# An eight-core HGRN2/GLA block: joined stages, merge behind each block of the second branch, one state step per 128 tokens

**Trace summary.** One profiled execution on the slowest core, in us unless ns is written; L12 is line 12 of the kernel. 1 busy time (PEld: TensorE's weight loads), 2 busy tenths in 40 slices (PEclk: granted clock), 3 DMA queues, 4 the chain that ended last, 5 costly groups with the idle time before them and its releaser, 6 DMA issues.

```text
span 711.4 us, 12588 instructions; the slowest of 8 cores (696.9 to 711.4 us)
## 1 busy us (share of the span) xinstructions
PE 605.3 (85%) x3494; PEld 294.6 (41%) x3560; DVE 402.7 (57%) x847; ACT 353.5 (50%) x833; POOL 266.2 (37%) x272
## 2 busy tenths in 40 slices
PE   1329699898999899999957999999998799999984
PEld 0204345454544344454532444444443344444441
DVE  2424678988877576867760223222223366678766
ACT  3426778887872664665322222222222466666663
POOL 3000026664567434543563222222222443443442
PEclk9959799999999899999977999999999999999998
DMA  8991200930069000000008980000000423424322
GB/s 172 210 227 57 95 2 2 139 43 2 2 86 139 14 2 1 3 1 1 2 1 134 168 143 1 1 1 0 1 1 0 149 99 139 152 87 158 102 97 89
DMA packets 28723, 48.40 MB, mean 68 GB/s; under 512 B 3168, under 2 KB 20720, under 8 KB 28656
## 3 DMA queue, kind: packets, MB, share of 16 engines
q0 software_dynamic: 18144, 18.43, 18.4%
q1 hardware_dynamic: 10512, 29.18, 12.9%
HBM read 57.63 MB, written 8.39 MB: 93 GB/s over the span
## 4 chain that ended last, share of the span: by engine, by line
PE 67%; DMA 10%; ACT 9%; issue 6%; DVE 5%; POOL 2%; DVEq 0%; ACTq 0%; POOLq 0%; SPq 0%
PE bank L432 59%; DMA arena<-w_in 6%; DMA arena<-w_a 2%; ACT arena L918 2%; PE bank L707 2%; PE bank L697 2%; ACT arena L730 2%; PE bank L670 1%; PE bank L681 1%; PE bank L750 1%; ACT L646 1%; ACT arena L646 1%; POOL arena L907 1%; PE bank L652 1%; DMA arena<-x 1%
## 5 line engine op out<-in xcount | busy, mean ns | idle before, releaser
L432 PE MATMUL bank<-arena 128*128 128x512 bf16 x2214 | 520.0, 387 | 49.6 <-DMA arena<-w_in 14.0
L432 PEld LDWEIGHTS bank<-arena 128*128 128x128 bf16 x2280 | 219.1, 99 | 310.9 <-issue 76.1
L725 POOL TENSOR_TENSOR arena<-arena 128x512 bf16<-128x512 f32 (+1 forms) x64 | 58.3, 914 | 148.7 <-DVE arena L719 122.5
L854 DVE TENSOR_TENSOR arena<-arena,bank 128x512 f32<-128x512 f32 x32 | 22.0, 687 | 120.2 <-PE bank L432 118.7
L858 POOL TENSOR_TENSOR arena<-arena 128x512 bf16<-128x512 f32 x32 | 40.5, 1265 | 128.8 <-DVE arena L856 128.6
L850 ACT ACTIVATE arena<-bank 128x512 f32<-128x512 f32 x32 | 19.1, 597 | 110.6 <-POOL arena L858 108.4
L719 DVE SCALAR_TENSOR_TENSOR arena<-arena,bank 128x128 f32<-128x128 f32 x192 | 56.0, 340 | 15.9 <-PE bank L707 14.5
L743 POOL TENSOR_TENSOR arena<-arena 128x512 bf16<-128x512 f32 x32 | 43.2, 1351 | 30.7 <-DVE arena L739 30.4
L730 ACT ACTIVATE arena<-bank 128x128 bf16<-128x128 f32 x128 | 33.7, 278 | 36.7 <-PE bank L697 36.3
L907 POOL TENSOR_TENSOR arena<-arena 128x1024 f32<-128x1024 f32 x16 | 38.8, 2427 | 20.9 <-DVE arena L938 11.5
L736 POOL TENSOR_TENSOR arena<-arena 128x4 f32<-128x4 f32 x32 | 34.6, 1081 | 31.7 <-DVE arena L733 30.1
(11 more groups left out here) (102 smaller groups left out, 721.8 us busy)
## 6 DMA issues: line engine op xcount, KB each, us to landing
arena<-x SPq DMA_DIRECT2D x32, 512.0 KB, 4.6
arena<-w_in POOLq DMA_DIRECT2D x11, 1024.0 KB, 15.3
out<-arena SPq DMA_DIRECT2D x16, 512.0 KB, 2.9
arena<-w_out POOLq DMA_DIRECT2D x2, 1024.0 KB, 29.3
arena<-w_g POOLq DMA_DIRECT2D x2, 1024.0 KB, 39.0
arena<-p SPq DMA_DIRECT2D x16, 128.0 KB, 3.4
arena<-w_a POOLq DMA_DIRECT2D x1, 1024.0 KB, 15.2
arena<-w_b POOLq DMA_DIRECT2D x1, 1024.0 KB, 20.5
```

What stands on the lines that cost most here:

```text
L432: ins = e.matmul(out, lhsT=l, rhs=r, start=(i == 0), stop=(i == n - 1))
L725: P.add("pool", lambda e, ebc=ebc, Sb_nxt=Sb_nxt, T_cur=T_cur: e.tensor_tensor(out=Sb_nxt[:, 0:nblk, :], in0=T_cur[:, 0:nblk, :], in1=ebc, ...
```

**Starting point.**

| what | value |
|---|---|
| time before, median of 3 runs | 710.39 us (709.93 to 710.83) |
| span of the profiled execution, slowest core | 711.4 us |
| spans of the 8 cores in it | 696.9 to 711.4 us |
| TensorE matmul busy | 605.3 us, 85%, 3494 instructions |
| VectorE busy | 402.7 us, 57%, 847 instructions |
| ScalarE busy | 353.5 us, 50%, 833 instructions |
| GpSimd busy | 266.2 us, 37%, 272 instructions |
| TensorE in the chain that ended last | 67% of the span |
| DMA in the chain that ended last | 10% of the span |

**Task.**

```python
def gated_linear_attention_chunked(q, k, v, log_g):   # CHUNK = 64, exact
    def step(state, inp):
        q_, k_, v_, g_ = inp
        b = jnp.cumsum(g_, axis=2)
        o_inter = jnp.einsum('bhcd,bhde->bhce', q_ * jnp.exp(b), state)
        ...                       # decay = exp(b_i - b_j) for j <= i, else 0
        scores = jnp.sum(q_[:, :, :, None, :] * k_[:, :, None, :, :] * decay, axis=-1)
        o_intra = jnp.einsum('bhij,bhje->bhie', scores, v_)
        new_state = exp(b_last) * state + einsum(k_ * exp(b_last - b), v_)
        return new_state, o_inter + o_intra

h = rms_norm(x, norm_pre[i])
qA, fA, iA, gA, qB, kB, vB, gB, aB, zA, zB = jnp.split(h @ w_in[i], split_points, axis=-1)
forget = lb + (1.0 - lb) * sigmoid(fA)                 # branch A, 4 heads of 128 x 128
o_a = gated_linear_attention_chunked(silu(qA) * DK_A ** -0.5, 1.0 - forget, iA, log(forget))
o_a = head_rms_norm(o_a, head_norm_a[i], H_A) * silu(gA)
log_alpha = log_sigmoid(aB @ w_gla_up[i] + b_gla[i]) / 16   # branch B, 4 heads of 64 x 128
o_b = gated_linear_attention_chunked(qB * DK_B ** -0.5, kB, vB, log_alpha)
o_b = head_rms_norm(o_b, head_norm_b[i], H_B) * silu(gB)
y = sigmoid(zA) * (o_a @ w_branch_a[i]) + sigmoid(zB) * (o_b @ w_branch_b[i])
x = x + rms_norm(y @ w_out[i], norm_post[i])
x = x + sigmoid(x @ w_ple_gate[i]) * rms_norm(p[i] @ w_ple[i], norm_ple[i])
```

**Change tried.** The barriers go; each buffer is registered with its address range, and a write waits for the last use of whatever overlaps it. PSUM banks are no longer fixed: the scheduler assigns one from a pool (`PD`: four banks for the dense products, `PG`: three for the tiles, bank 7 for the scores). The loads of w_in at the start go in the order f, q, v, gate. The merge of a block comes behind its branch-B tiles, `Wab` gets its own place and is loaded and scaled by the head norm weights during branch A; the scaling of each `oT` goes. Sigmoids become tanh, and activation tables are loaded where the scheduler places them. Within 128 tokens the log decays are shifted to the middle of the tile, so that one state step serves 128 tokens.

```diff
-    def barrier(self):
-        sinks = set(i for i in range(self.bar_start, len(self.ops)) if i not in self.has_succ)
-        self.pending["pool"] |= sinks
...
+            for h in op.allocs:
+                cand = [b for b in h.pool if b not in bank_last or bank_last[b].left == 0]
+                b = min(cand, key=lambda b: (bank_free.get(b, 0.0), h.pool.index(b)))
+                if b in bank_last:
+                    op.oth |= set(bank_last[b].users) - op.raw
...
+                if op.load is not None:
+                    eng.preload_act_table_set(SET_OF[op.load])
...
+        for g in (1, 0, 2, 3):
+            wa_load(g)
...
+                def sub(e, t3=t3, blk=blk):
+                    tv = t3.rearrange("p (t h j) -> p t h j", h=2, j=64)[:, :, 0, :]
+                    lv = Lb[:, blk, 8 * s + 1:8 * s + 9].rearrange("p (t h) -> p t h", h=2)[:, :, 0:1]
+                    return e.tensor_tensor(out=tv, in0=tv, in1=lv.to_broadcast([128, 4, 64]), op=ALU.subtract)
+                P.add("pool", sub, reads=["L%s%d" % (br, s + 1)], writes=[r3], cost=c_pool(256))
...
+                    P.add("pool", lambda e, blk=blk, t1=t1, Eb=Eb: e.tensor_tensor(
+                        out=qT[:, blk, :], in0=t1, in1=Eb, op=ALU.mult),
...
             def scf(e):
                 for h in range(4):
                     blk = h if isA else h // 2
-                    ins = e.matmul(scp[:, h, :], lhsT=kT[:, blk, tl], rhs=qT[:, h, tl], start=True, stop=True)
+                    e.matmul(scb[0:64, h, :], lhsT=kT[:, blk, ch0], rhs=qT[:, h, tl], start=True, stop=True)
+                    ins = e.matmul(scb[64:128, h, 64:128], lhsT=kT[:, blk, ch1], rhs=qT[:, h, ch1], start=True,
+                                   stop=True)
...
-                for c in range(2):
-                    def ointer(e, cl=cl, pr=pr, c=c, Sb_cur=Sb_cur):
-                            ins = e.matmul(op_[pr, h, :], lhsT=qT[:, h, cl], rhs=Sb_cur[:, blk, :],
-                    def pst(e, pr=pr):
-                            ins = e.matmul(pp[:, blk, :], lhsT=kt[pr, h, :],
-                                           rhs=vbf[pr, h * 128:(h + 1) * 128], start=first, stop=last)
+            def pst(e):
+                        ins = e.matmul(pp[:, h, :], lhsT=kt[:, h, :], rhs=vbf[:, h * 128:(h + 1) * 128], start=True,
+                                       stop=True)
...
+            def of(e):
+                op_ = ho.f().rearrange("p (h c) -> p h c", h=4)
+                for h in range(4):
+                    ins = e.matmul(op_[:, h, :], lhsT=smk[:, h, :], rhs=vbf[:, h * 128:(h + 1) * 128],
+                                   start=(h == 0), stop=(t == 0 and h == 3), skip_group_check=True)
+                if t > 0:
+                    for h in range(4):
+                        blk = h if isA else h // 2
+                        ins = e.matmul(op_[:, h, :], lhsT=qT[:, h, tl], rhs=Sbt[:, blk, :], start=False, stop=(h == 3),
+                                       skip_group_check=True)
...
-                        P.add("dve", lambda e, h=h: e.tensor_scalar(out=oT[:, h, tg_], in0=tpo[:, h, :],
-                                                                    scalar1=hn2[:, h:h + 1], scalar2=None, op0=ALU.mult),
+            P.add("dve", lambda e: e.tensor_copy(out=oT[:, :, tl], in_=hx.b()[:, 0:512].rearrange("p (b c) -> p b c",
...
+        def load_wab():
+            dma(Wab[0], wa_v, "Wab0", writes=["Wab0"], q="pool")
+            dma(Wab[1], wb_v, "Wab1", writes=["Wab1"], q="pool")
+            for i in range(2):
+                for k in range(4):
+                    P.add("dve", lambda e, i=i, k=k: e.tensor_scalar(
+                        out=Wab[i][:, k, :], in0=Wab[i][:, k, :], scalar1=hn2[:, 4 * i + k:4 * i + k + 1], scalar2=None,
...
+        def merge(s):
+            for fb in range(8):
+                hza, hzb, hoa, hob = ps(PD), ps(PD), ps(PD), ps(PD)
...
+                P.add("act", lambda e, ta=ta, h=hza: e.activation(out=ta, in_=h.f(), func=AF.Tanh, scale=0.5),
...
+                P.add("dve", lambda e, ta=ta, h=hoa: e.scalar_tensor_tensor(out=ta, in0=ta, scalar=1.0, in1=h.f(),
+                                                                            op0=ALU.add, op1=ALU.mult),
...
+        load_wb()
+        prep("A", 0)
+        for s in range(NS):
+            if s + 1 < NS:
+                prep("A", s + 1)
+            for tt in range(4):
+                tile("A", 4 * s + tt)
+        load_wab()
+        load_wz()
+        prep("B", 0)
+        for s in range(NS):
+            if s + 1 < NS:
+                prep("B", s + 1)
+            for tt in range(4):
+                tile("B", 4 * s + tt)
+            merge(s)
```

More of the change, by code:

```diff
@@ L22, with __init__, f, b @@
 TSWITCH = 1.3
+SET_OF = {"T": "silu_and_others", "L": "natural_log_exp_and_others"}
+XLAT = 0.15
+SLAT = 0.06
 class Op:
[L25 to L29, removed]
+    __slots__ = ("idx", "eng", "fn", "reads", "writes", "raw", "oth", "need_inc", "dma_key", "dma_cnt", "inc_cnt",
+                 "cost", "lat", "tset", "load", "deps", "prio", "dbytes", "allocs", "uses", "start", "after")
+class PS:
+    __slots__ = ("name", "pool", "bank", "users", "left", "banks")
+    def __init__(self, name, pool, banks):
+        self.name = name
+        self.pool = pool
+        self.banks = banks
+        self.bank = None
+        self.users = []
+        self.left = 0
+    def f(self):
+        return self.banks[self.bank][:]
+    def b(self):
+        return self.banks[self.bank][:].bitcast(BF16)
+def c_mm(n, cols):
+    return n * (cols / 2400.0 + 0.0035 if cols > 256 else 0.083 if cols > 64 else 0.06)
 def c_act(n, naps=0, acc=False):
-    return 0.1 + n / 1100.0 + 0.06 * naps + (0.09 if acc else 0.0)
+    return 0.17 + n / 1200.0 + 0.1 * naps + (0.2 if acc else 0.0)
 def c_dve(n, scan=False):
-    return 0.15 + (2 * n if scan else n) / 960.0
+    return 0.15 + (1.155 if scan else n / 960.0)
 def c_pool(n):
-    return 0.3 + n / 520.0
+    return 0.12 + n / 440.0
 class Prog:
@@ L45, in __init__, with buffer, add @@
         self.dma_counts = {}
[L46 to L62, removed]
+        self.buf_of = {}
+        self.names_of = {}
+        self.meets = {}
+        self.ranges = []
+        self.handles = {}
+    def buffer(self, key, arena, lo, hi, names):
+        self.meets[key] = [k for k, a, l, h in self.ranges if a == arena and l < hi and lo < h]
+        for k in self.meets[key]:
+            self.meets[k].append(key)
+        self.ranges.append((key, arena, lo, hi))
+        self.names_of[key] = list(names)
+        for n in names:
+            self.buf_of[n] = key
+    def add(self, eng, fn, reads=(), writes=(), dma_key=None, cost=0.3, lat=None, tset=None, after=None):
         op = Op()
         op.idx = len(self.ops)
-        op.line = sys._getframe(1).f_lineno if sys._getframe(1).f_code.co_name not in ("dma", "mm_acc") \
-            else sys._getframe(2).f_lineno
         op.eng = eng
@@ L75, in add @@
         op.cost = cost
-        op.lat = cost if lat is None else lat
+        op.lat = (cost + 0.17 if eng == "pe" else cost) if lat is None else lat
         op.tset = tset
+        op.load = None
         op.dbytes = 0
+        op.allocs = []
+        op.uses = []
+        op.after = after
         raw, oth = set(), set()
@@ L83, in add @@
         for w in op.writes:
[L84 to L87, removed]
+            same = [w]
+            if w in self.buf_of:
+                for k in self.meets[self.buf_of[w]]:
+                    same += self.names_of[k]
+            for n in same:
+                if n in self.last_writer:
+                    oth.add(self.last_writer[n])
+                oth.update(self.readers.get(n, ()))
+        for n in dict.fromkeys(op.reads + op.writes):
+            h = self.handles.get(n)
+            if h is not None:
+                if not h.users:
+                    op.allocs.append(h)
+                h.users.append(op.idx)
+                op.uses.append(h)
         for w in op.writes:
@@ L139, in schedule @@
                 succ[d].append(op.idx)
+            if op.after is not None:
+                succ[op.after.idx].append(op.idx)
+                ndeps[op.idx] += 1
+        for h in self.handles.values():
+            a = h.users[0]
+            todo, seen, before = list(h.users[1:]), set(), set()
+            while todo:
+                for d in ops[todo.pop()].deps:
+                    if d > a and d not in seen:
+                        seen.add(d)
+                        todo.append(d)
+                    elif d < a:
+                        before.add(d)
+            for d in before - set(ops[a].deps):
+                succ[d].append(a)
+                ndeps[a] += 1
         for op in reversed(ops):
@@ L144, in schedule, with arrive @@
             op.prio = best + op.lat
+        for h in self.handles.values():
+            h.left = len(h.users)
         order = {e: [] for e in ENGS}
```

(167 more changed lines are left out.)

1072 lines of the change are left out of this document (447 added, 625 removed).

**Outcome.** The kernel now needs 6.6% less time.

The changed kernel takes 663.5 us (median of 4 runs, 661.7 to 665.1) against 710.6 us before: ratio 0.934, interval 0.932 to 0.9365. It is 47 us faster, where 75 us were forecast, and lies 1.5 us outside the range of 610 to 662 us. Times here are medians of executions in which no core ran at a lowered clock throughout; a few others are left out.

A forecast was written before the change was run, and what follows sets the result against it. The prediction took TensorE to bound the kernel, busy 605 of 711 us, with gains from idle time, lowered clock and dropped matmuls. Sum: 710 - 27 - 18 - 4 - 16 - 10 = 635 us, range 610 to 662 us.

The forecast's parts named there:

- The start: First blocks: about half of the 45.5 us wait for w_in goes, 22 us, and 5 us more by the clock.
- The border before the merge: Barrier where the merge waits 15.2 us for w_a: merge work behind branch B's blocks and early weights take off 18 us.
- The border to the output stage: Border to the last stage, 4.7 us idle in 40: 4 us of those go.
- The state per 128 tokens: Two groups of 256 short matmuls, 43.9 us, halved: 22 us off, about 6 back for the scores, net 16 us.
- Fewer evictions, planned tables, filled gaps: Within the branches: fewer VectorE evictions, planned table loads, merge matmuls filling branch B's gaps; 10 us off, an estimate.
- The rival named: Reused buffers and PSUM banks make TensorE wait about 2.5 us at each of 32 branch tiles: near 715 us; slower 0.05.

**Why the forecast had the direction right and the size wrong.**

**The main cause of the gain: fewer and cheaper short products, and less time lost by TensorE.** On the six cores with complete traces TensorE's work (busy time with the clock taken out) fell from 594.2 to 568.5 us and its idle time from 96.6 to 74.1, while a lowered clock took 2 us back. The dense products took the same work before and after, 500.1 and 499.3 us; all of the fall is in the short ones, of 128 columns or fewer. Three undoings in the changed kernel show parts of the gain: merge matmuls kept from mixing with branch B cost 11.7 us (675.2 us), 248 short products put back in an unchanged order cost 9.2 us (672.7 us), the old order of the first weight loads cost 7.6 us (about 671 us). That is 28.5 of the 47 us; the parts need not add up exactly. The rest (no barrier before the merge, the better start, the cheaper form of the short products) is read from the traces and was not isolated.

**The start: 27 us forecast, 15 us came.** The forecast took half of the 45.5 us wait for the first weights off, 22 us, and 5 us for the clock. The step that failed is to take that wait in the chain for time that TensorE could get back: TensorE itself stood only 14.0 us for these weights, and 34.4 us before transposes of tiles, for the normed tile (27.5) or for a free bank (6.9). After, it stands 3.0 us for the weights, but still 23.9 us before transposes, the first 12.5 of them until the identity matrix had landed. Its idle time in the first 100 us fell from 50.0 to 36.0 us, 14 in place of 22, and its clock loss from 6.0 to 4.9, 1 in place of 5. With the old order of the weight loads put back in the changed kernel, the first dense block of the forget gate began at 50 us again, and the first 100 us lost 40.0 us, no more than with the new order. What shortened the start is the whole plan of the changed kernel; which part of it, stays open. The new order and the same model of landing times put into the kernel before made it 41 us slower.

**The border before the merge: forecast right, but a new border came.** The forecast took 18 us off for the barrier. Between 360 and 420 us the kernel before had 18.9 us of idle time and clock loss; after, TensorE is idle for 1.7 us from 260 to 500 us. The forecast did not see that the gate weights of the merge lie where branch A's weights lie, and so put the price of this at nothing. They can load only when branch A is done with those, and the first landed 11.5 us later. The planner had put the first gate product ahead of branch A's last block, so TensorE stood 4.3 us for the weights. ScalarE ran the merge's tanh between two table loads of 1.28 us, and the exponentials of that block, whose input was ready at 200.2 us, began at 204.1. With merge products kept behind branch A the kernel took 655.3 us, 8.2 us less; 7.9 us of wait on branch A's last chain remained. The Trainium skill ("Perfetto Trace Analysis", Tensor Engine Instruction) says that ScalarE, VectorE and GpSimd are strict FIFO; the trace agrees, ready exponentials stood behind the tanh and its table loads for 3.8 us.

**The border to the output stage: 4 us forecast, none came.** TensorE was idle 4.7 us of 40 before and 5.0 after, at a clock of 0.96 and 0.91. The step that failed is that the barrier's idle time would go with the barrier: its wait of 2.6 us went, and one of 3.6 us came, for a cast that stood behind an addition of 2.34 us on GpSimd. The first output tile has a chain of its own (square, power, add, copy, transpose). That no other matmul was left to fill it is argued, not shown by a run. Idle time and clock loss of the whole output stage went from 24.6 to 26.6 us.

**The state per 128 tokens: 16 us forecast, 9.2 shown by a run, about 21 in the trace.** The term took half of the listed busy time of 512 short products, 22 us, and gave 6 back for the scores. If each matmul of the traces is given the time until the next one starts, with the clock taken out, the state product and q times state went from 37.2 to 14.4 us and the scores from 8.7 to 10.7, net 20.8 us. Put back in the same order, 248 products cost 37 ns each, 9.2 us. Their form was cheaper than that of the products before (69 against 98 ns of busy time for the state product), so 9.2 us is a lower bound for the count; what the other form is worth was not run by itself. This term was not too large.

**Fewer evictions, planned tables, filled gaps: 10 us forecast.** The gaps were the part that counted: 11.7 us by the run without mixing. Planned tables saved no load, 43 loads of 1.28 us before and after. The fewer evictions were not isolated.

**The sum.** Adding up idle time, clock loss and work of TensorE on the slowest core, stretch by stretch, the gain was about 49 us: 15 at the start, 21 from 250 us to the output stage (barrier and filled gaps, forecast together at 28 with the rest of the last term) and 24.5 of work (forecast 16); the new border and what surrounds it between 100 and 250 us took 9 back and the output stage 2. Against the forecast that is 12 us short at the start, 7 in the middle, 9 at the new border and 6 in the output stage, and 8.5 more in the short products. So that the sum was only 28 us off is in part luck: the work that it undervalued made up for a quarter of what it had too high. The rival named (a wait of 2.5 us at every branch tile) did not occur; one product put ahead of ready work did.

**What to carry to other kernels.**

When barriers go, ask of every buffer that used to be protected by one which load now waits for which last reader, and what stands in the engine's queue behind that load: a product at the head of the queue that is not ready costs more than the wait itself, here 8.2 us for a wait of 4.3. Price a count of instructions in an unchanged order; with a list scheduler, an edit of costs moves the time by several us on its own, here by more than the 248 products cost. A wait in the chain is worth the time that TensorE itself stands for it, not its length: here 14.0 us of 45.5. Where the metric is the slowest core, look at all cores: a stall can cost some of them more than others.

**What the runs showed of the hardware.**

A VectorE operation with both inputs in SBUF was held by GpSimd. In the changed kernel's output stage the same operation took 2.75 us where it began 0.14 us into a GpSimd addition of 2.35 us, and 0.68 us without one beside it (start us, us):

```profile
573.70 2.35 POOL L977 TENSOR_TENSOR wk<-wk 128x1024 f32<-128x1024 f32 x1 [1.31 <-DVE wk L1014]
...
573.84 2.75 DVE L1040 SCALAR_TENSOR_TENSOR wk<-wk 128x512 f32<-128x512 f32 x1
...
578.62 0.68 DVE L1040 SCALAR_TENSOR_TENSOR wk<-wk 128x512 f32<-128x512 f32 x1
```

The Trainium skill ("SBUF — State Buffer", SBUF: two separate sides) says that the one that starts first has the shared ports for its whole instruction and the other blocks; the trace agrees: 2.75 us is the rest of the addition, 2.21, plus little less than the 0.68 us of the operation alone. It probably reached the path of branch A too: the VectorE product that makes k took 1219 ns on average against 761 before, after the q product beside it had moved to GpSimd; no run moved it back.

A short idle time of TensorE was followed by a lower clock. After it stood at the border of the branches, its granted clock was 0.54 between 210 and 215 us, close to the lower level of 1.2 GHz, although it was busy for 4.78 us of the 5 (busy us of PE, PEld, DVE, ACT, POOL, each with its count; granted clock; DMA share; GB/s):

```profile
205.00:210.00 5.00, 1.43 (x17) 1.29 (x18) 2.93 (x4) 4.19 (x9) 4.02 (x3) 0.77 1.19 181
210.00:215.00 5.00, 4.78 (x33) 2.96 (x31) 4.02 (x8) 3.82 (x13) 2.09 (x2) 0.54 1.10 184
215.00:220.00 5.00, 5.00 (x42) 2.63 (x40) 3.62 (x10) 2.34 (x12) 2.73 (x4) 1.00 0.00 0
```

The clock differed between the eight cores, which run the same program. In the profiled execution four of them ended at 651 to 652 us, the others at 658 to 662. Between 185 and 225 us the first four lost 1.6 to 1.9 us to the clock, the others 3.3 to 5.6; between 50 and 100 us the first four lost nothing, the others 1.3 to 4.5.
